# A two-layer hybrid trunk on one core: the mixer's order, the place of the norm factors, and a top-k in four parts

**Profile.** How to read it: one execution, slowest core, us unless ns; L and a number is a source line. 1 busy time by engine, 2 the same in 40 slices (tenths; PEclk the granted TensorE clock), 3 DMA queues, 4 the chain that set the end, 5 groups by cost and what they waited for, 6 DMA issues and landing times. The chain is left out here.

```text
span 1651.8 us, 15427 instructions
## 1 busy us (share of the span) xinstructions
PE 1330.7 (81%) x4028; PEld 668.4 (40%) x4028; DVE 966.3 (58%) x2547; ACT 635.2 (38%) x2016; POOL 971.9 (59%) x1030
## 2 busy tenths in 40 slices
PE   5887778789977679988996779978998787777776
PEld 4666223355632235444552235535563332222222
DVE  1527855745594955456576684564559695444444
ACT  2521334544343343445333343444434343333332
POOL 0001777647666666556666567554756777777772
PEclk9999899889999899989999899998999899999999
DMA  9152999979999999999999999998999999999996
GB/s 333 57 191 76 399 409 409 388 293 392 404 397 407 409 383 397 400 407 369 402 402 402 409 381 395 398 407 316 393 405 398 399 409 411 409 409 409 409 409 265
DMA packets 209926, 609.44 MB, mean 369 GB/s; under 512 B 18352, under 2 KB 76976, under 8 KB 209840
## 3 DMA queue, kind: packets, MB, share of 16 engines
q0 software_dynamic: 147456, 536.94, 82.3%
q1 hardware_dynamic: 60112, 69.14, 12.1%
q10 hardware_dynamic: 2272, 2.39, 0.5%
HBM read 607.34 MB, written 1.05 MB: 368 GB/s over the span
## 5 line engine op out<-in xcount | busy, mean ns | idle before, releaser
L721 PE MATMUL pe_sum<-rows_uv,diag 128*128 128x512 f32 x2048 | 990.7, 624 | 255.3 <-DMA rows_uv<-in_experts_v,expert 141.2
L970 DVE SCALAR_TENSOR_TENSOR rows_uv<-rows_uv,h_bank 128x1024 f32<-128x1024 f32 x512 | 607.9, 1219 | 277.3 <-DMA rows_uv<-in_experts_u,expert 260.1
L1310 POOL DMA_INDIRECT rows_uv<-in_experts_u,expert x512 | 483.6, 945 | 417.5 <-DVE expert L1289 158.4
L721 PEld LDWEIGHTS pe_sum<-rows_uv,diag 128*128 128x128 f32 x2048 | 377.3, 196 | 820.9 <-issue 604.8
L1321 POOL DMA_INDIRECT rows_uv<-in_experts_v,expert x512 | 487.8, 953 | 234.4 <-issue 124.9
L496 ACT ACTIVATE gelus<-dots 128x1 f32<-128x1 f32 x512 | 102.1, 199 | 570.8 <-DVE rows_uv L970 567.6
L507 ACT ACTIVATE diag<-id_sb,weights 128x128 f32<-128x128 f32 x512 | 205.6, 402 | 27.9 <-PE pe_sum L721 11.7
L501 ACT ACTIVATE weights<-gelus,gate 128x1 f32<-128x1 f32 x512 | 150.7, 294 | 16.6
L833 PE MATMUL s_bank<-ring,hT 128*128 128x308 f32 x320 | 88.8, 433 | 1.6 <-ACT hT L554 1.6
L833 PEld LDWEIGHTS s_bank<-ring,hT 128*128 128x128 f32 x320 | 62.5, 196 | 30.6 <-issue 11.5
L595 ACT ACTIVATE z<-s_bank 128x308 f32<-128x308 f32 x24 | 10.2, 424 | 115.1 <-PE s_bank L833 115.1
(11 more groups left out here) (176 smaller groups left out, 819.1 us busy)
## 6 DMA issues: line engine op xcount, KB each, us to landing
ring<-in_w_in SPq DMA_DIRECT2D x20, 1232.0 KB, 25.4
ring<-in_w_out SPq DMA_DIRECT2D x14, 1024.0 KB, 17.1
ring<-in_w_q SPq DMA_DIRECT2D x14, 1024.0 KB, 26.4
rows_uv<-in_experts_u,expert POOLq DMA_INDIRECT x512, 10.8
rows_uv<-in_experts_v,expert POOLq DMA_INDIRECT x512, 10.9
rows_uv<-in_w_in SPq DMA_DIRECT2D x4, 1232.0 KB, 13.7
rows_uv<-in_w_out SPq DMA_DIRECT2D x2, 1024.0 KB, 13.4
z<-in_ffn_gains SPq DMA_DIRECT2D x4, 512.0 KB, 7.5
```

The costliest lines, as they stand in the source:

```text
L721: last = nc.tensor.matmul(pe_sum[c][:, :], diag[:, i % DIAGS, :], rows_uv[:, 1, p % SLOTS, c * CH:(c + 1) * CH], start=(p == PE_SLOTS[0]), ...
L970: V.scalar_tensor_tensor(rows_uv[:, 0, b, :], rows_uv[:, 0, b, :], 1.0, h2_bank[:, :], ALU.mult, ALU.mult, accum_out=dots[:, p:p + 1]).the ...
L1310: G.indirect_dma_start(rows_uv[:, 0, b, :], None, experts_u, bass.IndirectOffsetOnAxis(ap=expert[:, tile % T, p:p + 1], axis=0)).then_inc( ...
```

**Starting point.**

- median of 3 executions: 1652.15 us (1650.92 to 1655.59)
- the profiled execution: 1653.65 us, span 1651.8 us
- TensorE (PE) busy: 1330.7 us, 81%
- VectorE (DVE) busy: 966.3 us, 58%
- ScalarE (ACT) busy: 635.2 us, 38%
- GpSimd (POOL) busy: 971.9 us, 59%
- moved by DMA: 609.44 MB, mean 369 GB/s; 536.94 MB of them gathered expert rows

**Computes.**

```python
h = rmsnorm(x, norm_mix)
z = h @ w_in                       # 1024 -> 2464, split into four head groups
oa = rmsnorm(diff_attention(aq, ak, av)) # 4 heads, 2 maps each
ob = rmsnorm(latent_attention(...))      # "mla": two small projections, then 4 heads
oc = rmsnorm(spatial_gating(gelu(zc)))   # "sgu": 128x128 weights per group
od = rmsnorm(dilated_attention(dq, dk, dv))
x = x + concat(oa, ob, oc, od) @ w_out
h2 = rmsnorm(x, norm_ffn)
q = (h2 @ w_q).reshape(T, 8, 2, 64)          # 8 heads, two halves
s = einsum(q, sub_keys)                      # 8 x 2 lists of 128 scores
sv, si = top_k(s, 16)                        # then 16 x 16 sums of pairs
top, pos = top_k(sv[0] + sv[1], 16)          # expert number from si and pos
a = gelu(einsum(h2, exp_u[expert]))          # 128 experts per token
x = x + einsum(softmax(top) * a, exp_v[expert])
```

**Change tried.**

- The rows of x are transposed without their norm factor; the factor is applied when z is copied out of PSUM. In the same way h2 is turned as x times the gain, and its factor goes on the key scores and on the copy of h2 that the dot products read.
- The latent group's rotations, scores and weighing come before the dilated group's. Its transposes stand ahead of z's last chunk.
- In the first step, chunks 0 and 1 of the second tile's z are done after the last head group, 2 and 3 after the second half of the key scores. The places of some weight chunks and the waits of their loads change with this.
- Three of the four parts of the mixed row are squared when the first signal (`mix_done` 1) comes, the dilated part after the second.
- The top-k of keys and pairs, the expert numbers and the gates are done for two heads at a time (four parts). Gathers of a part wait for that part's expert numbers.
- `AHEAD`, the picks of a tile that are done in its own step, goes from 20 to 28, and `PACE` has new numbers.

```diff
-    AHEAD = 20
+    AHEAD = 28
     PACE_BY_POINT = (
-        ("in", 2), ("lam", 1), ("z0", 3), ("z1", 3), ("z2", 3), ("z3", 3), ("latent", 2), ("latent2", 2),
-        ("z4", 1), ("z5", 2), ("cT", 1), ("diff", 4), ("z6", 1), ("gate", 3), ("gate2", 2), ("z7", 1), ("dil", 6),
-        ("diffT", 2), ("pv diff", 2), ("mla", 1), ("dilT", 1), ("pv dil", 2), ("mlaT", 2), ("pv mla", 2), ("mixed", 4),
-        ("mixed2", 2), ("mixT", 1), ("proj0", 3), ("proj1", 5), ("ffn", 2), ("ffn2", 2), ("h2T", 1), ("peerq0", 3),
-        ("keys0", 4), ("peerq1", 1), ("keys1", 1), ("top0", 2), ("top1", 2), ("pairs0", 2), ("pairs1", 2),
-        ("onehot", 2),
+        ("in", 2), ("lam", 2), ("z0", 4), ("z1", 4), ("z2", 4), ("z3", 4), ("latent", 0), ("latent2", 1),
+        ("z4", 4), ("z5", 4), ("cT", 1), ("diff", 3), ("gate", 1), ("gate2", 1), ("z6", 4), ("mlaT", 1), ("mla", 2),
+        ("z7", 4), ("dil", 2), ("diffT", 2), ("pv diff", 1), ("mlaP", 1), ("pv mla", 1), ("dilT", 1), ("pv dil", 1),
+        ("mixed", 2), ("mixed2", 1), ("mixT", 1), ("proj0", 6), ("proj1", 6), ("ffn", 1), ("h2T", 1), ("peerq0", 6),
+        ("keys0", 2), ("peerq1", 5), ("keys1", 1), ("top", 2), ("pairs", 2), ("onehot", 1),
     )
-    PACE_AHEAD = {"top0": 5, "top1": 8, "pairs0": 10, "pairs1": 12, "onehot": 15}
-    GROUPS = ("diff", "dil", "mla")
+    PARTS = 4
+    PART = PICKS // PARTS
+    PACE_AHEAD = {(1, "top"): 1, (1, "pairs"): 4, (1, "onehot"): 7, (2, "top"): 10, (2, "pairs"): 13, (2, "onehot"): 16,
+                  (3, "top"): 19, (3, "pairs"): 22, (3, "onehot"): 25}
+    GROUPS = ("diff", "mla", "dil")
...
-        jobs += [("qkT", "dil")] + more(0) + turn("diff")
-        jobs += [("mlaT", 0), ("mlaT", 1)] + more(1) + turn("dil") + turn("mla") + more(2, 3)
+        jobs += [("qkT", "dil")] + turn("diff") + turn("mla") + turn("dil") + more(0, 1)
         jobs += [("mixT", 0), ("mixT", 1)] + more(4) + [("h2T", 0), ("h2T", 1)]
         for j in range(2):
             jobs += [("peerq", j), ("keys", 2 * j), ("keys", 2 * j + 1)]
-            if j == 0:
-                jobs += more(*range(5, NW))
+            jobs += more(5, 6, 7) if j == 0 else more(2, 3)
...
-                    if not z_kept:
-                        act.wait_ge(rstd_ready, power_at("mix_in") + 1)
-                        own.go(A.activation(wide[:, t, :], x[:, t, :], ACT.Copy, scale=rstd[:, 0:1]), h_ready)
...
-                                own.go(A.activation(z[:, c * WC:(c + 1) * WC], take("z", c)[:, 0:WC], ACT.Copy), s_emptied)
+                                if c == 0:
+                                    act.wait_ge(rstd_ready, power_at("mix_in") + 1)
+                                own.go(A.activation(z[:, c * WC:(c + 1) * WC], take("z", c)[:, 0:WC], ACT.Copy, scale=rstd[:, 0:1]), s_emptied)
...
                     for n in range(1, 4):
+                        if n == 3:
+                            act.wait_ge(mix_done, 2)
                         square(mix[:, GROUP * n:GROUP * (n + 1)], scores[:, 0, GROUP * n:GROUP * (n + 1)], 7 + n)
...
+                        own.link(V.tensor_tensor(wide[:, t, cols], x[:, t, cols], ffn_gain[:, cols], ALU.mult), h2_ready)
 
                     at("ffn")
                     dve.wait_ge(squared, squares_by(11))
-                    dve.wait_ge(ffn_loaded, 16)
                     mean("ffn", 0, 1, sumsq[:, 11:12], D)
                     power("ffn")
-                    at("ffn2")
-                    own.link(V.scalar_tensor_tensor(wide[:, t, :], x[:, t, :], stat("ffn"), ffn_gain, ALU.mult, ALU.mult), h2_ready)
...
-                    for part in range(2):
+                    for part in range(PARTS):
...
-                        dve.wait_ge(s_emptied, S_AT["keys", 2 * part + 1] + 1)
-                        for j in range(2):
-                            top16([(top_v[:, i, :], top_i[:, i, :], key_scores[:, i, :]) for i in range(2 * h0 + 4 * j, 2 * h0 + 4 * j + 4)])
-                            between(f"top{j}")
+                        dve.wait_ge(s_emptied, S_AT["keys", part // 2 * 2 + 1] + 1)
+                        top16([(top_v[:, i, :], top_i[:, i, :], key_scores[:, i, :]) for i in range(2 * h0, 2 * h0 + 2 * ph)])
+                        between("top")
...
+                            if pre and tile == this and p % PART == 0:
+                                pool.wait_ge(experts_ready, p // PART + 1)
                             fetch_u(tile, p)
...
-                        pool.wait_ge(s_filled, S_AT["peerq", 1] + 1)
-                    pool.wait_ge(experts_ready, 1)
+
+                        pool.wait_ge(s_filled, S_AT["next z", NW - 1] + 1)
                     fetch_until(this, AHEAD + POOL_LEAD)
```

More of the change, by code:

```diff
@@ L303, in chunk_at, with loads_before @@
             return places[place][:, 0:KC * n].rearrange("p (k n) -> p k n", k=KC)
-        def loads_before(layer, t):
+        def loads_before(layer, t, place):
+            first = 3 if place < 2 else 1
             if layer == 0:
-                return 2 * t
-            return 2 * T + (layer - 1) * 4 * T + 4 * t
+                return first
+            return first + 2 * (T - 1) + (layer - 1) * 4 * T + 4 * t
         issuer = {"sync": nc.sync, "scalar": nc.scalar, "tensor": nc.tensor, "vector": nc.vector, "gpsimd": nc.gpsimd}
@@ L403, in chunk_place @@
                     if both:
-                        place = c if c < NW + 2 else c - NW - 2 if c < NW + 6 else c - 6
-                        return place, 16 if c < NW + 2 else 32
+                        if c < NW + 2:
+                            return c, 16
+                        if c < NW + 4:
+                            return c - NW - 2, 32
+                        if c < NW + 6:
+                            return c - 4, 32
+                        return c - NW - 6, 48
                     first = NW if z_kept else 0
-                    return c % RING, 16 * (loads_before(layer, t) + (c - first) // RING + 1)
+                    return c % RING, 16 * (loads_before(layer, t, c % RING) + (c - first) // RING + 1)
                 def wait_used(sp, c):
@@ L449, in sync_program @@
                             load(c)
+                        load_ffn_gain()
                         for c in range(2):
@@ L452, in sync_program @@
                             load(NW + 2 + c)
[L453 to L457, removed]
+                        for c in range(4):
                             wait_used(sp, NW + c)
-                            load(NW + 6 + c)
+                            load(NW + 4 + c)
                         for i in range(1, T):
@@ L497, in weigh_pick @@
                         act.wait_ge(dot_gelud, n + 1)
-                        if p % (PICKS // 2) == 0:
-                            act.wait_ge(gates_ready, 2 * tile + p // (PICKS // 2) + 1)
+                        if p % PART == 0:
+                            act.wait_ge(gates_ready, PARTS * tile + p // PART + 1)
                         h, k = divmod(p, TOPK)
@@ L629, in scalar_program @@
                     exps("diff")
-                    if both:
-                        act.wait_ge(next_rstd, 1)
-                        own.go(A.activation(wide[:, 1, :], x[:, 1, :], ACT.Copy, scale=rstd[:, NEXT:NEXT + 1]), next_h)
+                    empty_z_until(7 * WC)
+                    at("mlaT")
+                    for j, dst in enumerate((qT["mla"][0:MQ, :, :], kT["mla"][0:MQ, :, q_at])):
+                        bank = take("mlaT", j)[0:MQ, :].rearrange("p (b q) -> p b q", b=4)
+                        own.go(A.activation(dst, bank, ACT.Copy), s_emptied)
+                    at("mla")
+                    exps("mla")
                     empty_z_until(IN_W)
+                    own.go(A.activation(values["dil"][:, t, :], z[:, Z_DV:Z_DV + GROUP], ACT.Copy), values_ready)
                     if both:
@@ L643, in scalar_program @@
                     exps("dil")
-                    empty_next(0)
                     at("diffT")
                     turned("diff")
[L647 to L653, removed]
+                    at("mlaP")
+                    turned("mla")
                     at("dilT")
                     turned("dil")
-                    at("mlaT")
-                    turned("mla")
-                    at("mixed")
                     act.wait_ge(mix_done, 1)
@@ L663, in scalar_program @@
                     for n in range(1, 4):
+                        if n == 3:
+                            act.wait_ge(mix_done, 2)
                         square(mix[:, GROUP * n:GROUP * (n + 1)], scores[:, 0, GROUP * n:GROUP * (n + 1)], 7 + n)
-                    empty_next(2, 3)
+                    at("mixed")
+                    if both:
+                        act.wait_ge(next_rstd, 1)
+                    empty_next(0, 1)
                     at("mixT")
@@ L685, in scalar_program @@
                             bank = take("keys", 2 * j + c)
```

(101 more changed lines are left out.)

55 lines of the change are left out of this document (24 added, 31 removed).

**Predicted.** The prediction took the kernel as DMA-bound at 409 GB/s from about 160 us, so the first gather's start and later dips count. Opening terms of about 24 us plus 1 us later gave 1652 - 24 - 1 = 1627 us, range 1611 to 1641.

**Effect.** Run time went up by 1.9%.

The changed kernel takes 1681.59 us in the median of 4 runs (1680.89 to 1689.25), beside 1651.54 us (1646.17 to 1655.59) for the kernel before. The ratio is 1.0194, with a 95% interval from 1.0158 to 1.0229. The profiled execution took 1689.25 us, at the upper end of these runs, with a span of 1687.3 us.

The account below looks back on a forecast made before the run.

Parts of the forecast that it names:

- the last one: Later tiles: same bytes moved; the new pace may win or lose some, counted as 1 us won.
- the dips to 330 and 300 GB/s in the mixers: Kernel before, 360 to 400 and 1120 to 1160 us: below 409 GB/s, 8 and 11 us lost.
- the z points of the second tile that use up picks without work: Later tiles: the second tile's empty z points use picks before its mixer, so the new pace may lose more.
- The gain of the quarter: Opening's top-k: a quarter of the heads takes about 13 us where a half takes 25.5, saving 12 to 12.5.
- The top-k's share: Opening: the saving of 12 to 12.5 us from doing the top-k for a quarter of the heads.
- The mixer and the factors: Opening: mixer order 5 to 6 us, factor off the start path some 4, factor before h2 some 2.
- The factor taken off the start: Start path of the opening: taking the norm factor off it is worth some 4 us.
- The mixer's order: Opening's mixer: second tile's z chunks 0 and 1 leave busy TensorE, latent chain gives some back; 5 to 6 us.
- The last term, the factor before h2: Opening, before h2: taking the norm factor off there is worth some 2 us.
- two z chunks of the second tile at the very end: Opening: z chunks 2 and 3 go to the very end, their old place taken by chunks 0 and 1.
- bound by DMA once gathers run: From about 160 us on: engines fetch expert rows at 409 GB/s wherever nothing holds them up.
- The strongest way to the other side: Second tiles' mixers, fewer picks per point, three interleaved top-k parts: two or three 8 to 11 us stalls, 1655 us; slower 0.04.

**Why the prediction was wrong.**

The forecast was 1627 us, range 1611 to 1641, with 0.91 for faster; the kernel took 1681.59 us, 1.0194 times the time before. The step that decided it was the last one, that the later tiles move the same bytes at the same rate and may be counted as 1 us won. Counted as time in which DMA moved less than its 409.5 GB/s, the later stages lost about 40 us and the opening won 4 in place of 24; that is in the profiled executions, which lie 35.5 us apart where the medians lie 30.

- **Main cause, first half: the pace numbers.** The table that says how many expert picks are woven in at each point of the mixer was rewritten. With the top-k put back to two parts the kernel took 1665.1 us; with the old pace numbers put back as well it took 1642.95 us. So the new numbers cost 22 us. The idle DMA time of the three stages in which picks are woven into a mixer was 45.1 us with the new numbers and 23.7 with the old; in the third tile these picks (48 to 96) took 167 us at 361 GB/s with the new ones and 143 us at 384 GB/s with the old. Of the 45.1 us, 41 lie between picks 64 and 80. There the two-part kernel stands at the points from the dilated group to the transposed mixed row, which have 13 picks in the new table and 23 in the old, while the eight z points have 32 in place of 17. The prediction had seen both things that make this up, the dips to 330 and 300 GB/s in the mixers, and the z points of the second tile that use up picks without work; it netted them to a win of 1 us. There was no ground for a sign: a gather can only be issued when a dot product or a matmul has freed a slot, the slots hold 8 picks (20 us of DMA at 2.56 us a pick), and how the picks lie over the points decides whether the slots run dry. But moving ten picks from the z points to just these points of the changed kernel gave back only 3.5 us, within the noise: the idle time moved to picks 56 to 80, so it takes more than those. The new table also gives the two projections and the two query searches 23 picks in place of 12; which of its numbers cost most was not separated.
- **Main cause, second half: the top-k in four parts with 28 picks ahead.** Put back to two parts and 20 ahead, the changed kernel went from 1681.6 to 1665.1 us; put alone on the kernel before, they took it from 1653.9 to 1665.7. The share of the parts and that of the 28 picks were not separated. The gain of the quarter was counted where it shows, before the first gather, and not what three later parts do to the dot products behind it. In the last tile VectorE took 75 us for 28 picks, 2.68 us each, where DMA needs 2.56; before, it took 47 us for 20, 2.35 each. VectorE was full both times and waited for no gather, but now it was the slower of the two: GpSimd waited 10.8 us for slots in that stretch in place of 0.6 us, and the rate was 367 GB/s in place of 409. Half-size instructions add to it: the one-hot product takes 1.22 us on 1024 elements and 0.69 us on 512, so two halves cost 1.38, and VectorE's work rose by 27.6 us over the kernel. The Trainium skill, "VectorE: DVE Perf Modes", section "The TRN2 errata — SBUF-src ops pay a fixed extra latency per instruction", puts an fp32 tensor_tensor add of N elements at (N+151)/0.96 ns; the comparisons and products of this trace agree, 691 ns against 691 for 512 elements and 1225 against 1224 for 1024.
- **The opening was mis-sized.** The expert numbers came 15.4 us earlier (143.06 for 158.42), where 24 were forecast. The top-k's share was 11.2 us, near the 12 to 12.5 forecast (VectorE starts the search at 128.73 us for 132.89, and needs 14.6 us for 25.8). The mixer and the factors, put at 12, gave 4.2. The factor taken off the start was worth more than its 4 us: the first z matmul came at 11.89 us for 18.54, 6.7 earlier. The mixer's order, put at 5 to 6, is the term that failed: up to the mixed row the lead had grown only to 7.8 us, and then TensorE had not finished the z chunks 0 and 1 that were moved there until 93 us, and went on 4.2 us ahead of the old time, 2.6 after the projection. The last term, the factor before h2, put at 2, gave 1.7 and brought it back to about 4.2. TensorE's granted clock was also lower, on average 0.77 of 2.4 GHz from 40 to 80 us and 0.88 from 80 to 120, in place of 0.91 and 1.00: it stood at its lower level, 1.2 GHz, from 69 to 85 and again from 96 to 99 us, when the projection began.
- **And what came earlier was not the thing that counts.** The first gather starts at 144 us (the forecast had 134), but the eight slots fill and wait. The forecast put two z chunks of the second tile at the very end and did not count what stands behind them: ScalarE empties these two chunks before it makes the gates and copies h2, VectorE idles for 16.71 us, and the first dot comes at 165.52 us (164.29 before). That wait is real but costs little: with the gates and the copy of h2 made ahead of the two z chunks the first dot came at 157.82 us, and the time, 1683.5 us, did not fall.
- **A cost that was left out.** The prediction said that later tiles move the same bytes. They move 4.19 MB more: four output weight chunks were loaded at about 114 to 131 us before, in a stretch where DMA was mostly idle, and are loaded from 148 us on now, beside the gathers. That shift alone, on the kernel before, cost 6.8 us (ratio 1.0046, 1.0028 to 1.0065).
- **What was right.** The kernel is bound by DMA once gathers run: the plateau was 409 GB/s in every run, and the time follows the sum of the stretches in which it is not reached. The Trainium skill, "DMA: Bandwidth & Descriptors", section "Where 436 GB/s comes from", puts the limit for transfers between HBM and SBUF at about 358 GB/s per core, half of what the two cores of a stack share, and that of the fabric at 435. This kernel runs on one core and its traces hold 409 for 40 us at a time, above the first and below the second; the measurement decides. What is left of the change, the mixer's new order and the places of the norm factors, z chunks and loads, does pay, though elsewhere than forecast: with two parts and the old pace the changed kernel is 10.9 us faster than the one before (ratio 0.9938, 0.9914 to 0.9962), and 9 us of idle DMA time less are in the mixer stages. Which of them pays was not separated. The strongest way to the other side, as it was put, named the cause (mixers and interleaved parts that stall the gathers), at 1655 us and a chance of 0.04, both far too low.

**What to carry to other kernels.**

When a kernel is bound by one stream, write down for each stage the time in which that stream moves less than it can, before and after; a gain ahead of the stream counts only as far as the stream's first stall moves with it. An interleaving table is tuned to the code beside it: a change that rewrites it has an unknown sign and deserves a wide range, and the code change should be timed with the old table first. Before splitting work that shares an engine with the stream's consumers, take the engine's time per item, all its work in the stage included and no wait for the stream, and compare it with the stream's: here 2.35 us against 2.56 was free, 2.68 was not.

**What the runs showed that was not expected.**

- VectorE at 43.94 of 47 us costs nothing (409 GB/s), and at 71.48 of 75 us costs 8 us (367 GB/s). The busy share, 93 and 95%, does not tell the two apart; picks per microsecond do.
- 4.19 MB moved out of a stretch with idle DMA cost 6.8 us, of 10.2 that they take at 409.5 GB/s.
- TensorE's granted clock was lower in a stretch of the opening in which it had less work. The window from 40 to 80 us has 28.87 us of TensorE work at 0.77 in the changed kernel and 34.19 us at 0.91 in the one before:

```profile
40.00:80.00 40.00, 28.87 (x129) 21.52 (x128) 18.18 (x72) 18.26 (x59) 0.00 (x0) 0.77 0.12 39
```

```profile
40.00:80.00 40.00, 34.19 (x155) 24.45 (x154) 20.97 (x89) 19.69 (x58) 0.00 (x0) 0.91 0.21 70
```

Between 69 and 85 us the changed kernel's clock stood at half, its lower level, and again from 96 to 99 us:

```profile
69.00:85.00 16.00, 11.60 (x48) 10.09 (x48) 6.65 (x27) 6.23 (x25) 0.00 (x0) 0.50 0.00 1
96.00:99.00 3.00, 2.96 (x7) 2.44 (x8) 0.00 (x0) 0.00 (x0) 0.00 (x0) 0.52 0.58 206
```

The 32 matmuls of the first half of the output projection, the same work, took 8.83 us in the changed kernel, which began them in that second stretch, and 7.14 before:

```profile
96.04 8.83 PE L920 MATMUL v_bank<-rows_uv,hT 128*128 128x256 f32 x32 [1.58 <-ACT hT L558]
```

```profile
100.28 7.14 PE L915 MATMUL v_bank<-rows_uv,hT 128*128 128x256 f32 x32 [1.81 <-ACT hT L554]
```
